# Two transformer blocks on one core: the factor 1/rms of a norm applied behind the matrix products

## The diff under test

For every norm of `h` but the ones called `between` and `finish` (and the norm of `mem`), DVE writes `y = h * gain` and doesn't wait for the root. The root is called a factor. POOL makes it alone, from ACT's sum of squares (`factor`: one TENSOR_SCALAR for mean plus EPS, then the power), and it is multiplied in where products leave PSUM: as the `scale` of ACT's activation, and as the scalar of a DVE `tensor_scalar` or `scalar_tensor_tensor` in place of a copy or a product. The MoE multiplies `y` and the router's logits by it in DVE. ACT and DVE wait for the two factors of a norm once, at the head of the stage that uses them (`wait_factor`). The sums of squares of these norms get columns of their own (`FACTOR0`), two norms in turn.

Three orders change with it. In the stages with a norm that isn't fused, ACT squares a tile inside the turning, behind that tile's `xh`, and no longer ahead of the turning. In `residual`, DVE's `scale` of t1 stands ahead of the low part behind which it stood. On POOL, `load_gain` of the next norm stands behind the two factors, and those wait for ACT's squares.

```diff
+def late(s):
+    return s.kind == "prenorm" and s.src == "h"
+def factor_at(s, t):
+    return (FACTOR0 + 2 * (s.norm % 2) if late(s) else 0) + t
...
+            def factor(s, t):
+                at = factor_at(s, t)
+                pool.wait_ge(squares, 2 * s.norm + t + 1)
+                link(nc.gpsimd.tensor_scalar(stat[:, at:at + 1], stat[:, at:at + 1], 1.0 / D, EPS, ALU.mult, ALU.add))
+                power(at, 1)
...
                 if s.kind in ("prenorm", "between", "finish"):
                     for t in range(T):
-                        root(t, 1)
+                        if late(s):
+                            factor(s, t)
+                        else:
+                            root(t, 1)
...
-                    act.activation(out_v[:, 0, columns(s, i)], bank[4][:, :], func).then_inc(taken[0], 1)
+                    act.activation(out_v[:, 0, columns(s, i)], bank[4][:, :], func, **scaled(s, 0)).then_inc(taken[0], 1)
...
-                if s.kind in ("prenorm", "between") and not s.fused:
+                if s.kind in ("prenorm", "between") and not s.fused and not late(s):
                     for t in range(T):
                         square(s, t)
...
+                    elif s.src == "norm" and late(norm_of(s)) and not norm_of(s).fused:
+                        for t in range(T):
+                            if t or not s.early:
+                                keep_split(s.turn, s.chunk, range(2 * t, 2 * t + 2))
+                            square(norm_of(s), t)
...
             def scale(s, t):
                 roots[0] += 1
-                dve.wait_ge(rooted, roots[0])
+                if not late(s):
+                    dve.wait_ge(rooted, roots[0])
...
+                if late(s):
+                    vec.tensor_tensor(yv[:, t, :], hv[:, t, :], gain[:, :], ALU.mult).then_inc(normed, 1)
+                    return
...
                 signal(h_ready[1], 191)
+                scale(nxt, 1)
                 if dense:
                     low_wide(s.wide + 1 + i, WP - 2 if after(nxt).early else WP - 1)
-                mean(nxt, 1)
-                scale(nxt, 1)
...
+                wait_factor(s)
+                for t in range(T):
+                    vec.tensor_scalar(yv[:, t, :], yv[:, t, :], factor_of(s, t), None, ALU.mult)
...
-                    vec.tensor_tensor(o, sl, up, ALU.mult).then_inc(taken[t], 1)
+                    vec.scalar_tensor_tensor(out=o, in0=up, scalar=factor_of(s, t), in1=sl, op0=ALU.mult, op1=ALU.mult)\
+                        .then_inc(taken[t], 1)
```

More of the change, by code:

```diff
@@ L64 @@
 HEADS0 = 144
+FACTOR0 = 184
 X0 = 6144
-COUNTED = ("wide", "out", "down", "turn", "norm", "h", "soft", "heads", "mixed")
+COUNTED = ("wide", "out", "down", "turn", "norm", "h", "soft", "heads", "mixed", "root")
 PIECES = T * WP
@@ L133, in prenorm @@
         fused = src == "h" and stages[-1].kind in ("setup", "residual", "gated") and stages[-1].moe is None
-        add("prenorm", what=dict(src=src, fused=fused), norm=1)
+        add("prenorm", what=dict(src=src, fused=fused), norm=1, root=T)
     def turn(src, mode, chunk=0, hook=False, scale=1.0, by_half=False):
@@ L140, in turn @@
             (src == "norm" or src == "y" and stages[-1].ahead)
+        if src in ("norm", "y"):
+            of = [p for p in stages if p.kind == "prenorm"][-1]
+            factor[chunk] = of if src == "norm" and late(of) else None
         add("turn", mode, dict(src=src, chunk=chunk, hook=hook, early=early, scale=scale, by_half=by_half))
     def linear(blocks, width, col=0, chunk=0, func=""):
-        add("linear", what=dict(blocks=blocks, width=width, col=col, chunk=chunk, func=func), wide=blocks, out=blocks)
+        add("linear", what=dict(blocks=blocks, width=width, col=col, chunk=chunk, func=func, factor=factor[chunk]), wide=blocks, out=blocks)
     def first_keys(width, blocks):
@@ L155, in gated @@
         n = units if moe is None else 0
-        add("gated", what=dict(units=units, moe=moe, last=last), wide=n, out=n, down=n, h=1)
+        add("gated", what=dict(units=units, moe=moe, last=last, factor=factor[0]), wide=n, out=n, down=n, h=1)
     def softmax(heads, comps, chunks, dv, causal, width, which, layer, v_blocks=2, chunk=0):
@@ L196, in plan @@
     gated(MOE_UNITS, 1)
-    add("between", norm=1, h=1)
+    add("between", norm=1, h=1, root=T)
     for layer in range(4):
@@ L245, in plan @@
         gated(FFN_UNITS, None, last=layer == 3)
-    add("finish", norm=1)
+    add("finish", norm=1, root=T)
     return stages, c
@@ L303, in shift_of, with norm_of @@
     return [p.shift for p in PLAN if p.wide <= n and p.kind in ("linear", "residual", "attention", "gated")][-1]
+def norm_of(s):
+    return [p for p in PLAN[:PLAN.index(s)] if p.kind == "prenorm"][-1]
 def of_memory(s):
@@ L655, in _ @@
         def _(pool):
-            step, roots = [0], [0]
+            step, means = [0], [0]
             def link(ins):
@@ L663, in root, with power @@
             def root(at, n):
-                roots[0] += 1
-                pool.wait_ge(mean_ready, roots[0])
+                means[0] += 1
+                pool.wait_ge(mean_ready, means[0])
+                power(at, n)
+            def factor(s, t):
[3 more added lines that the diff above has]
+                power(at, 1)
+            def power(at, n):
                 nc.gpsimd.tensor_tensor(stat[:, at:at + n], stat[:, at:at + n],
@@ L789, in square, with factor_of, scaled, wait_factor @@
                     act.wait_ge(h_ready[t], s.h)
-                act.activation(yv[:, t, :], (tv if mem else hv)[:, t, :], ACT.Square, accum_out=stat[:, t:t + 1])\
+                at = factor_at(s, t)
+                left = qk[:, 2048 + t * D:2048 + (t + 1) * D] if late(s) else yv[:, t, :]
+                act.activation(left, (tv if mem else hv)[:, t, :], ACT.Square, accum_out=stat[:, at:at + 1])\
                     .then_inc(squares, 1)
+            def factor_of(s, t):
+                at = factor_at(s.factor, t)
+                return stat[:, at:at + 1]
+            def scaled(s, t):
+                return {"scale": factor_of(s, t)} if s.factor else {}
+            def wait_factor(s):
+                if s.factor:
+                    act.wait_ge(rooted, s.factor.root + T)
             def linear(s):
                 out_v = rows_of(s)
+                wait_factor(s)
                 func = {"": ACT.Copy, "silu": ACT.Silu, "sigmoid": ACT.Sigmoid, "gelu": ACT.Gelu}[s.func]
@@ L1577, in every @@
                 weigh()
+                for t in range(T):
+                    own = comb[:, t * ALL:(t + 1) * ALL]
+                    ins = vec.tensor_scalar(own, own, factor_of(s, t), None, ALU.mult)
+                ins.then_inc(way.weights, 1)
+                dve.wait_ge(way.weights, 6)
                 with dve.Fori(0, PAIRS) as q:
```

58 lines of the change are left out of this document (42 added, 16 removed).

## The program it belongs to

```python
def rmsnorm(x, g):
    xf = x.astype(jnp.float32)
    y = xf * lax.rsqrt(jnp.mean(xf * xf, axis=-1, keepdims=True) + EPS)
    return (y * g.astype(jnp.float32)).astype(x.dtype)

def swiglu(h, w_gu, w_down):
    gate, up = jnp.split(h @ w_gu, 2, axis=-1)
    return (jax.nn.silu(gate) * up) @ w_down
```

```python
        hn = rmsnorm(x, norm_mix[i])
        ...   # mix: differential attention, hgrn2, chunked sgu, differential attention
        x = x + mix
        x = x + mem_cross_attention(rmsnorm(x, norm_cross[i]), mem_n, ca_w_q[i], ca_w_kv[i], ca_w_o[i])
        x = x + swiglu(rmsnorm(x, norm_ffn[i]), ffn_w_gu[i], ffn_w_down[i])
```

## Where the time went without the edit

| | |
|---|---|
| median of 3 runs (lowest to highest) | 2596.8 us (2596.73 to 2596.82) |
| span of the profiled execution | 2594.1 us |
| PE busy | 2502.8 us, 96% of the span, 11922 instructions |
| PE weight loads (beside PE) | 1860.6 us, 72% |
| DVE busy | 1314.2 us, 51% |
| ACT busy | 1072.4 us, 41% |
| POOL busy | 55.1 us, 2% |
| memory traffic | 546.12 MB, mean 211 GB/s |

### Profiler output for the unedited kernel

One profiled execution on the slowest core, in us unless ns is written; L12 is line 12 of the kernel. 1 busy time (PEld: TensorE's weight loads), 2 busy tenths in 40 slices (PEclk: granted clock), 3 DMA queues, 4 the chain that ended last, 5 costly groups with the idle time before them and its releaser, 6 DMA issues.

```text
span 2594.1 us, 32882 instructions
## 1 busy us (share of the span) xinstructions
PE 2502.8 (96%) x11922; PEld 1860.6 (72%) x11922; DVE 1314.2 (51%) x1945; ACT 1072.4 (41%) x1640; POOL 55.1 (2%) x87
## 2 busy tenths in 40 slices
PE   8999998899998899999999999999999999999998
PEld 6876433586442577878888887888787887778887
DVE  5654111563121566565557756555656555665554
ACT  4453111352111455454454445444454444644443
POOL 0000000000000000000000000000000000000000
PEclk9999999999999999999999999999999999999999
DMA  7548999638999545365552155554445554353653
GB/s 246 185 150 325 387 409 409 233 134 344 381 409 409 188 132 169 130 212 185 178 170 98 66 180 173 184 189 174 167 159 181 191 194 146 114 180 121 226 188 103
DMA packets 149982, 546.12 MB, mean 211 GB/s; under 512 B 17047, under 2 KB 17248, under 8 KB 149736
## 3 DMA queue, kind: packets, MB, share of 16 engines
q1 hardware_dynamic: 144664, 526.04, 56.7%
q0 software_dynamic: 4912, 17.43, 2.2%
q10 hardware_dynamic: 288, 1.05, 0.1%
HBM read 543.39 MB, written 2.63 MB: 210 GB/s over the span
## 4 chain that ended last, share of the span: by engine, by line
PE 82%; DVE 6%; DMA 5%; ACT 3%; issue 3%; POOL 1%; SPq 0%; ACTq 0%; DVEq 0%; POOLq 0%
PE bank L2089 20%; PE bank L2091 19%; PE bank L2090 19%; PE bank L2367 7%; PE bank L2395 3%; DMA stage_w<-in_wide 2%; PE bank L2170 2%; DVE low_w L1193 2%; PE bank L2686 1%; PE bank L2656 1%; DMA pair_w<-in_wide 1%; DMA pair_d<-in_down 1%; PE bank L2771 1%; DVE y L1247 1%; ACT high_w L759 1%
## 5 line engine op out<-in xcount | busy, mean ns | idle before, releaser
L2089 PE MATMUL bank<-high_w,xh 128*128 128x512 f32 x2112 | 844.6, 400 | 28.2 <-DVE xl L1208 10.6
L1193 DVE TENSOR_TENSOR low_w<-stage_w,high_w 128x1024 fp32r<-128x1024 f32 x528 | 641.2, 1223 | 390.9 <-ACT high_w L759 365.8
L2091 PE MATMUL bank<-high_w,xl 128*128 128x512 f32 x2112 | 827.6, 392 | 0.0
L2090 PE MATMUL bank<-low_w,xh 128*128 128x512 f32 x2112 | 826.4, 391 | 0.0
L759 ACT ACTIVATE high_w<-stage_w 128x1024 fp32r<-128x1024 f32 x528 | 555.0, 1059 | 210.1 <-PE bank L2091 183.2
L2089 PEld LDWEIGHTS bank<-high_w,xh 128*128 128x128 f32 x2112 | 398.8, 189 | 124.6 <-issue 26.2
L2091 PEld LDWEIGHTS bank<-high_w,xl 128*128 128x128 f32 x2112 | 398.7, 189 | 85.6
L2090 PEld LDWEIGHTS bank<-low_w,xh 128*128 128x128 f32 x2112 | 399.5, 189 | 78.2
L1551 DVE TENSOR_TENSOR qk<-qk,bank 128x256 f32<-128x256 f32 x32 | 13.5, 422 | 226.5 <-ACT qk L897 226.5
L2089 PE MATMUL bank<-high_d,hidden_h 128*128 128x512 f32 x320 | 124.9, 390 | 0.0
L2091 PE MATMUL bank<-high_d,hidden_l 128*128 128x512 f32 x320 | 124.5, 389 | 0.0
(11 more groups left out here) (317 smaller groups left out, 2778.7 us busy)
## 6 DMA issues: line engine op xcount, KB each, us to landing
stage_w<-in_wide SPq DMA_DIRECT2D x592, 512.0 KB, 4.5
pair_w<-in_wide SPq DMA_DIRECT2D x128, 512.0 KB, 13.5
stage_d<-in_down SPq DMA_DIRECT2D x120, 512.0 KB, 4.4
proj<-in_wide SPq DMA_DIRECT2D x64, 512.0 KB, 13.1
pair_d<-in_down SPq DMA_DIRECT2D x64, 512.0 KB, 14.6
proj<-in_down SPq DMA_DIRECT2D x32, 512.0 KB, 14.5
gain<-in_gains POOLq DMA_DIRECT2D x19, 512.0 KB, 4.5
skew<-bias_dram POOLq DMA_DIRECT2D x1, 1536.0 KB, 14.8
```

What stands on the lines that cost most here:

```text
L1193: vec.tensor_tensor(low_w[:, w], stage_w[:, w], high_w[:, w].bitcast(F32), ALU.subtract)\
L2089: pe.matmul(o, hi, wh, start=start, stop=False)
L2090: pe.matmul(o, hi, wl, start=False, stop=False)
L2091: return pe.matmul(o, lo, wh, start=False, stop=stop)
```

## On the chip

Change in run time: +0.31%.

The changed kernel takes 2606.26 us (median of 6 runs, 2601.97 to 2609.69) against 2596.81 for the kernel before in the same series (6 runs, 2596.11 to 2600.65). The ratio is 1.0031 with an interval from 1.0022 to 1.0041, so it is slower by 8 us (5.7 to 10.6); the two medians lie 9.45 us apart. The forecast of 2606.3 stands beside 2606.26. The profiled execution is the slowest of the six (2609.69, span 2607.9).

A forecast was written before the change was run, and what follows sets the result against it. PE, busy 96% of the span, was taken as the bound, so only its waits and clock count. 3.8 + 4.1 + 3.4 - 1.9 - 0.5 - 0.8 + 0.4 + 0.4 + 0.6 = +9.5 gave 2606.3 us, range 2598 to 2613.

The forecast's parts named there:

- Gain load of norm 3, +3.8: At norm 3, POOL's gain load, queued behind norm 2's factors, lands late and delays PE's low part: +3.8 us (3.0 to 4.4).
- Gain load of norm 7, +4.1: At norm 7 (`mem`), the gain load issued behind norm 6's factors delays PE's low part: +4.1 us (3.6 to 4.9).
- Clock, +3.4: Behind the stalls at norms 3 and 7, PE's granted clock falls and matmuls slow: +3.4 us for two (0 to 4.8).
- MoEs, -1.9: Ahead of each MoE, PE's wait for `y` and t0's wait of 0.17 go: -1.9 us for two MoEs.
- behind the SwiGLU, -0.5: Behind a dense SwiGLU, PE's wait for `y` of 0.26 goes, at two places: -0.5 us.
- Start, -0.8: At the kernel's start, a wait of 0.80 for a low part behind t1's scale goes: -0.8 us.
- Passages to the SwiGLU, +0.4: Cross attention to dense SwiGLU: t0's earlier `y` gains 0.8, t1's moved scale takes it back: +0.1 each, +0.4 us in all.
- Products, +0.4 and +0.6: Slower copies with a per-row operand in differential attention, +0.4 us; `silu` and gate product in each SwiGLU's first unit, +0.6.
- A wait for a factor: Sign against the prediction: a new wait for a factor at ACT's or DVE's stage starts; about half a microsecond spare at the queries.
- POOL beside DVE: Factors on POOL while DVE makes low parts: one overlap in the trace showed neither held up, so no term in the sum.
- the rival with POOL holding up DVE: Factors hold up DVE's scales or low parts at SwiGLU passages, MoEs and stalls, 8 us at most: 2610 us, chance 0.1.

The follow-up runs named there:

- the second profile: Profile from running the changed kernel once more, unchanged, on the chip of the follow-up runs: 1.0028 to the kernel before, 2605.56 us.
- the load ahead: Changed kernel with POOL loading the next gain ahead of the two factors at norms 2, 3 and 6, run twice: 0.9994 and 0.9988 to the kernel before.
- the squares ahead: Changed kernel with ACT's squares of the norms that aren't fused put back ahead of the turning, POOL's order as changed: 0.9982 to the kernel before, 2593.84 us.
- the filled stalls: Changed kernel with 8 and 10 matmuls on the identity in the two stalls: 1.0011, 2601.98 us; a first try with too many: 1.0314, 2684.07 us.
- the late load alone: Kernel before, with POOL loading the gains of norms 3 and 7 only after ACT's first square of that norm: 1.0034, 2606.85 us.
- the scale behind: Changed kernel with DVE's scale of t1 in `residual` put back behind the low part; alone: 0.9993 to the kernel before, 2597.46 us.
- the load ahead and the scale behind: Changed kernel with gain load ahead of the factors and scale of t1 behind the low part, run twice: 0.9951 and 0.9954, 2586.81 and 2588.06 us.
- the one at the SwiGLU only: Changed kernel with the load ahead, and the scale behind only at the four passages to the dense SwiGLU: 0.9989 to the kernel before, 2596.85 us.

## Looking back

### Why the prediction was right, step by step

- **Gain load of norm 3, +3.8.** Right in mechanism and place. The wait grew by 3.3 (0.32 to 3.65), in the second profile by 3.1. The term is half a microsecond too large: POOL's TENSOR_SCALAR took 0.19 (bounds 0.1 and 0.56), the load landed in 4.2 (4.4 taken).
- **Gain load of norm 7, +4.1.** The wait grew by 4.1 (0.33 to 4.41), in the second profile by 4.5. Right; but a microsecond of it is left when the load is early and goes only with ACT's order, as the runs with the load or the squares ahead show. I had said that what the change saves ACT at this place is eaten by the load; in fact ACT is later there.
- **Clock, +3.4.** Some 5 in the first profile, one of two falls in the second, 4 to 5 by the filled stalls. Right in kind, a little small.
- **MoEs, -1.9, and behind the SwiGLU, -0.5.** The waits for `y` are gone at all four places. By the same matmuls in both profiles PE gains 1.4 and 1.3 at the MoEs and 0.5 and 0.5 behind the SwiGLU: 2.7 and 1.0, more than forecast. DVE's two products on the MoE's `y` took 0.75 each by their group (0.694 with constants in the earlier trace rows), and in front of the router 0.56 of the 2.05 us of idle time in the earlier trace rows are left. They are hidden, as said:

```profile
233.72 1.42 DVE L1502 TENSOR_SCALAR y<-y,stat 128x1024 f32<-128x1024 f32 x2
235.70 0.38 DVE L1507 SCALAR_TENSOR_TENSOR stat<-bank,stat 128x20 f32<-128x20 f32 x2 [0.56 <-PE bank L2365]
```

- **Start, -0.8.** Wrong. The wait at 16.52 of the earlier trace rows is gone, and by 19 us PE is 2 us ahead, but 0.4 of it is left at 40 us and nothing at 43. PE runs into weights that haven't landed, and so do ACT and DVE ahead of it (timeline of PE, then ACT):

```profile
39.65 0.50 PE L2185 MATMUL bank<-high_w,xh 128*128 128x512 f32 x1 [1.69 <-DVE low_w L1255]
43.02 0.50 PE L2185 MATMUL bank<-high_w,xh 128*128 128x512 f32 x1 [1.72 <-DVE low_w L1255]
...
40.65 1.06 ACT L795 ACTIVATE high_w<-stage_w 128x1024 fp32r<-128x1024 f32 x1 [2.31 <-DMA stage_w<-in_wide]
```

  Before, PE waited 0.67 there, at 42.27. The transfers set this stretch in both kernels, so what PE gains ahead of it is given back; I named no next late thing there but the turning. The stretch also scatters: the matmul that starts at 45.26 in the kernel before starts at 46.99 in the run with the late load alone, whose start is the same code. So does the first residual, where PE waits 2.80 for a low part in the first profile of the changed kernel (at 214.14), 1.91 in the second and 1.58 before.
- **Passages to the SwiGLU, +0.4.** The step as forecast holds against the kernel before: the waits of 0.17 and 0.62 went to 0 and 0.37, and 0.67 for the low part came. Net, PE gains some 0.25 at each, 1.0 in all, where I had a loss of 0.4. And I priced the gain at 0.8 and took it as eaten in any case. The runs with the scale behind show that some 1.2 is to be had at each passage, and that the moved scale alone takes four fifths of it.
- **Passages to the cross attention: not in the sum at all.** The same move of the scale costs 0.5 to 0.65 at each of four; against the kernel before, PE loses some 0.25 at each, 1.0 in all. I had looked for waits for `y` there in the trace of before, found none, and didn't ask what the scale does to the low part behind it.
- **Products, +0.4 and +0.6.** PE's four waits for copies in the differential attention went from 1.33 and 1.60, twice, to 1.42 and 1.69, twice, in the second profile, 0.36 in all: right. In the first the last of them is 1.28, and they add up to what they were. The first gates cost 0.1 in all (PE's four waits for them sum to 1.1, before 1.0), not 0.6: ACT's `silu` and DVE's product are longer (0.475 and 0.481 by their groups), but low parts stand ahead of them on DVE anyway.

With the terms as measured (3.3, 4.1, 4 to 5 for the clock, -2.7, -1.0, 0, -1.0, +1.0, 0.4, 0.1) the sum is 8 to 9 where I had 9.5. The errors at the start (0.8 too hopeful), at the gates (0.5 too dear) and at the passages cancel, and the clock, taken too small, makes up for the gains at the MoEs and the SwiGLU, which I took too small as well. That the number came out within a tenth of a microsecond is luck; that the sign and the size did is the two loads and the clock.

**A wait for a factor.** I had called a new wait for a factor at a stage's start a sign against me, and had seen half a microsecond to spare at the queries. ACT waits at the heads of two stages, norm 2's and then norm 3's, in both profiles:

```profile
498.49 0.69 ACT L851 ACTIVATE proj<-bank,stat 128x512 f32<-128x512 f32 x1 [0.94 <-POOL stat L700]
529.41 0.69 ACT L851 ACTIVATE proj<-bank,stat 128x512 f32 x1 [1.61 <-POOL stat L700]
```

It costs nothing that shows. At norm 2 PE waits for a low part that waits for the gain, not for ACT, and between norm 3 and the next norm its waits are those of before within 0.1 us each.

**POOL beside DVE.** I took from the earlier trace rows that neither engine holds up the other. The changed kernel shows it otherwise, for one side. POOL and DVE at the first passage to the SwiGLU (timelines; the low parts start at 1125.27, above):

```profile
1118.39 0.18 POOL L695 TENSOR_SCALAR stat<-stat 128x1 f32<-128x1 f32 x1 [91.70 <-ACT qk L829]
1118.66 0.56 POOL L700 TENSOR_TENSOR stat<-stat,minus_half 128x1 f32<-128x1 f32 x1
1125.30 1.24 POOL L695 TENSOR_SCALAR stat<-stat 128x1 f32<-128x1 f32 x1 [6.08 <-ACT qk L829]
1126.62 1.41 POOL L700 TENSOR_TENSOR stat<-stat,minus_half 128x1 f32<-128x1 f32 x1
```

The same pair takes 0.18 and 0.56 beside an idle DVE, and 1.24 and 1.41 when a low part of DVE has begun 0.03 and 0.22 us earlier. DVE's low parts keep their 1.223 us on the mean of 528. The Trainium skill, in "SBUF — State Buffer", section "SBUF: two separate sides", says that whichever starts first keeps the shared ports for its whole instruction; POOL's rows agree with that. Where POOL begins first, that rule would have DVE wait, and no row shows it. So the rival with POOL holding up DVE fell, and the reverse happens without harm: nobody waits for POOL at these places.

### What to carry to other kernels

When a step loses its place in a chain, look at what is queued behind it on its engine: here the root was taken off the path, and the transfer behind it in POOL's order, which had nothing to do with the root, was put on it. When a step is made ready earlier and therefore moved ahead of another one, ask whether its old place was late at all; left where it stood, it gave another 5.9 us here. And a stall on a matrix engine is to be priced with the slow matmuls that can follow it: here 2.5 us behind each stall of some 4 us in one execution, and nothing behind a stall of 3.4 us in another.

### What the runs showed of the hardware that was not expected

Whether the clock falls behind a wait near 3 us differs between executions of the same code. PE's fillers behind the second MoE's end are the same 22 matmuls in all kernels. Behind waits of 2.42 to 2.90 us they took 9.71 us in six profiles, behind 2.66 in another 11.27, and behind 3.08 and more 11.40 to 12.55. Two of the profiles, the changed kernel again and the squares ahead (timelines of PE):

```profile
860.93 9.71 PE L2180 MATMUL bank<-ident 128*128 128x512 f32 x22 [2.81 <-issue]
```

```profile
857.51 12.55 PE L2175 MATMUL bank<-ident 128*128 128x512 f32 x22 [3.08 <-issue]
```

The mean granted clock of the profiles lies between 0.988 and 0.994, so some 15 us of 2600 hang on where it falls, more than most terms of the sum. The span times the mean clock is a rough measure that takes this out; it is rough since a fall that begins while PE still waits is counted as a cost of the clock. Averaged over all executions of a run it is 2574 to 2576 for the kernel before in its four series, 2578 and 2577 for the changed one, 2580 for the late load in the kernel before, 2572 for both runs with the load ahead, and 2566 to 2568 for all three runs with the load ahead and the scale behind (the one at the SwiGLU only among them). By it waits are 2 to 3 of the changed kernel's 8 us (the terms above without the clock come to 4), and what the two moves together give back, some 20 us, is about half waits and half clock.
